# The last stage of a two-block model: for three of eight tiles GpSimd applies the inverse root and the norm weights

### What does this kernel compute?

```python
def rmsnorm(x, w=None):
    xf = x.astype(jnp.float32)
    y = xf * lax.rsqrt(jnp.mean(xf * xf, axis=-1, keepdims=True) + NORM_EPS)
    if w is not None:
        y = y * w.astype(jnp.float32)
    return y.astype(x.dtype)

def second_block(x, c, ...):
    ...
        h2 = modulate(rmsnorm(x, norm2_w[l]), shift2, scale2)
        ffn = hierarchical_moe(h2, w_group[l], b_group[l], w_expert[l], b_expert[l], w1[l], w3[l], w2[l])
        x = x + gate2[:, None, :] * ffn.astype(x.dtype)
    return rmsnorm(x, final_norm_w)

def reference(...):
    x = first_block(...)
    return second_block(x, ...)
```

### What was edited?

For tiles 2, 4 and 6 VectorE takes the inverse root as before but leaves out the product. GpSimd, behind all its gathers, does that product in two passes over the tile: one multiplies by the inverse root, a scalar for each partition, the other by the norm weights. VectorE keeps tiles 0, 1, 3, 5 and 7. The semaphore `normed` becomes two, one for each engine, and the queue of SyncE waits for the one that belongs to the tile; the order of the stores stays.

```diff
--- before.py
+++ after.py
@@ -2987,13 +2987,22 @@
         inv = sb("fin_inv", [P, TT])
         w = sb("fin_w", [P, D])
         gathered = [sem(f"fin_gathered{s}") for s in range(DEEP)]
-        loaded, first, gated, added, squared, meaned, rooted, inverted, normed, stored = (
+        loaded, first, gated, added, squared, meaned, rooted, inverted, scaled, stored = (
             sem("fin_" + n) for n in ("loaded", "first", "gated", "added", "squared", "meaned",
-                                      "rooted", "inverted", "normed", "stored"))
+                                      "rooted", "inverted", "scaled", "stored"))
+        normed = [sem("fin_normed_dve"), sem("fin_normed_pool")]
         block = ctx.enter_context(nc.Block())
 
         @block.gpsimd
         def _(pool):
+            def scale(t):
+
+                pool.wait_ge(inverted, t + 1)
+                pool.wait_ge(loaded, 16)
+                pool.tensor_scalar(m.res[:, t, :], m.res[:, t, :], inv[:, t:t + 1], None, ALU.mult).then_inc(scaled, 1)
+                pool.wait_ge(scaled, t // 2)
+                pool.tensor_tensor(m.res[:, t, :], m.res[:, t, :], w[:], ALU.mult).then_inc(normed[1], 1)
+
             for t in range(TT):
                 s = t % DEEP
                 if t >= DEEP:
@@ -3003,6 +3012,8 @@
                     pool.indirect_dma_start(y[j][s][:], None, d["y_rows"],
                                             bass.IndirectOffsetOnAxis(ap=m.slot[:, j, t:t + 1], axis=0)
                                             ).then_inc(gathered[s], 16)
+            for t in range(2, TT, 2):
+                scale(t)
 
         @block.vector
         def _(dve):
@@ -3014,8 +3025,9 @@
                 dve.wait_ge(rooted, t + 1)
                 dve.reciprocal(inv[:, t:t + 1], std[:, t:t + 1]).then_inc(inverted, 1)
                 dve.wait_ge(inverted, t + 1)
-                dve.scalar_tensor_tensor(m.res[:, t, :], m.res[:, t, :], inv[:, t:t + 1], w[:], ALU.mult,
-                                         ALU.mult).then_inc(normed, 1)
+                if t % 2 or t == 0:
+                    dve.scalar_tensor_tensor(m.res[:, t, :], m.res[:, t, :], inv[:, t:t + 1], w[:], ALU.mult,
+                                             ALU.mult).then_inc(normed[0], 1)
 
             dve.wait_ge(loaded, 16)
             for t in range(TT):
@@ -3054,7 +3066,10 @@
         def _(sp):
             sp.dma_start(w[:], d["final_norm_w"].partition_broadcast(P)).then_inc(loaded, 16)
             for t in range(TT):
-                sp.wait_ge(normed, t + 1)
+                if t % 2 or t == 0:
+                    sp.wait_ge(normed[0], (t + 1) // 2 + 1)
+                else:
+                    sp.wait_ge(normed[1], t // 2)
                 sp.dma_start(out[:, t, :], m.res[:, t, :]).then_inc(stored, 16)
             sp.wait_ge(stored, 16 * TT)
```

### What did one profiled run look like?

How to read it: one execution, slowest core, us unless ns; L and a number is a source line. 1 busy time by engine, 2 the same in 40 slices (tenths; PEclk the granted TensorE clock), 3 DMA queues, 4 the chain that set the end, 5 groups by cost and what they waited for, 6 DMA issues and landing times. The chain is left out here.

```text
span 3369.3 us, 40566 instructions
## 1 busy us (share of the span) xinstructions
PE 3091.4 (92%) x14608; PEld 2224.1 (66%) x14608; DVE 1526.0 (45%) x1980; ACT 1153.9 (34%) x1666; POOL 1116.7 (33%) x573
## 2 busy tenths in 40 slices
PE   8999999989999989999899997999985999999992
PEld 5666666458888878864444445999644777777772
DVE  4444444331111111366301343445336777777774
ACT  3333333011111122321211222333213777777773
POOL 1100110224334434410001122223100788878884
PEclk9999999999999999999899998999996999999996
DMA  2000001211111132274300013000205999999995
GB/s 95 26 20 20 20 32 51 100 45 43 50 50 50 62 115 98 93 266 146 126 25 7 32 60 148 14 14 26 113 23 196 343 368 374 370 369 370 373 370 206
DMA packets 116291, 446.95 MB, mean 133 GB/s; under 512 B 14658, under 2 KB 15618, under 8 KB 111314
## 3 DMA queue, kind: packets, MB, share of 16 engines
q1 hardware_dynamic: 102740, 393.66, 31.7%
q0 software_dynamic: 7984, 28.66, 2.6%
q10 hardware_dynamic: 5456, 23.10, 1.7%
HBM read 401.18 MB, written 44.10 MB: 132 GB/s over the span
## 5 line engine op out<-in xcount | busy, mean ns | idle before, releaser
L2921 DVE TENSOR_TENSOR moe_w_low<-moe_raw_up,moe_w_high 128x1024 fp32r<-128x1024 f32 x288 | 436.8, 1555 | 156.0 <-ACT moe_w_high L2861 156.0
L2784 POOL TENSOR_TENSOR moe_w_low<-moe_raw_down,moe_w_high 128x1024 fp32r<-128x1024 f32 x144 | 417.0, 2930 | 148.9 <-ACT moe_w_high L2871 148.9
L2861 ACT ACTIVATE moe_w_high<-moe_raw_up 128x1024 fp32r<-128x1024 f32 x288 | 304.6, 1061 | 187.7 <-PE ps L2824 110.4
L91 PE MATMUL ps<-x1T_high,w_up_high 128*128 128x512 f32 x704 | 274.7, 390 | 3.5 <-PEq L3144 3.5
L91 PE MATMUL ps<-x1T_low,w_up_high 128*128 128x512 f32 x704 | 274.5, 390 | 0.0
L91 PE MATMUL ps<-x1T_high,w_up_low 128*128 128x512 f32 x704 | 274.3, 390 | 0.0
L2839 PE MATMUL ps<-moe_w_high,moe_x_high 128*128 128x512 f32 x576 | 229.2, 398 | 4.2 <-DVE moe_x_low L2952 4.2
L2841 PE MATMUL ps<-moe_w_high,moe_x_low 128*128 128x512 f32 x576 | 225.9, 392 | 0.0
L2840 PE MATMUL ps<-moe_w_low,moe_x_high 128*128 128x512 f32 x576 | 225.4, 391 | 0.0
L801 POOL TENSOR_TENSOR w_up_high<-w_up,consts 128x1024 fp32r<-128x1024 f32 x44 | 83.4, 1895 | 382.9 <-PE ps L91 285.5
L446 DVE TENSOR_REDUCE top<-ps 128x1 f32<-128x256 f32 (+7 forms) x128 | 91.0, 753 | 240.3 <-PE ps L342 240.1
(11 more groups left out here) (452 smaller groups left out, 6182.6 us busy)
## 6 DMA issues: line engine op xcount, KB each, us to landing
moe_raw_up<-in_w SPq DMA_DIRECT2D x288, 512.0 KB, 9.3
moe_raw_down<-in_w SPq DMA_DIRECT2D x144, 512.0 KB, 6.4
w_ada<-in_w_ada SPq DMA_DIRECT2D x48, 512.0 KB, 5.2
w_up<-in_ffn_w_up SPq DMA_DIRECT2D x22, 1024.0 KB, 4.8
w_down<-in_ffn_w_down SPq DMA_DIRECT2D x44, 512.0 KB, 3.5
y_rows<-xT ACTq DMA_DIRECT2D x36, 512.0 KB, 8.3
qkv_raw<-in_attn_w SPq DMA_DIRECT2D x22, 512.0 KB, 3.5
y_rows<-zero_rows SPq DMA_DIRECT2D x1, 8192.0 KB, 27.8
```

Of the source, the lines that this page charges most:

```text
L91: ins = pe.matmul(out, stationary, moving, start=start and n == 0, stop=stop and n == last)
L2784: pool.tensor_tensor(w_low[:, down_slot(k)], raw_down[:, k], w_high[:, down_slot(k)].bitcast(F32), ALU.subtract).then_inc(down_low, 1)
L2861: act.activation(w_high[:, up_slot(n)], raw_up[:, n], ACT.Copy).then_inc(up_high, 1)
L2921: dve.tensor_tensor(w_low[:, up_slot(n)], raw_up[:, n], w_high[:, up_slot(n)].bitcast(F32), ALU.subtract).then_inc(up_low, 1)
```

### What were the times without the change?

| what | value |
|---|---|
| median of 3 runs | 3373.82 us (3372.82 to 3375.2) |
| time of the profiled execution | 3371.12 us |
| its span from first to last instruction | 3369.3 us |
| busy, TensorE matmuls | 3091.4 us (92%) |
| busy, VectorE (DVE) | 1526.0 us (45%) |
| busy, ScalarE (ACT) | 1153.9 us (34%) |
| busy, GpSimd (POOL) | 1116.7 us (33%) |
| first gather of the last stage | 3323.11 us after the start |

### Did it help?

| | before | after |
|---|---|---|
| median of 11 runs each | 3374.2 us | 3382.84 us |
| span of the profiled execution | 3369.3 us | 3380.5 us |
| first gather of the last stage | 3323.11 us | 3327.15 us |
| last stage, from its first gather to the end of the span | 46.19 us | 53.35 us |

What follows compares the result with a forecast made beforehand. The prediction took VectorE to set the pace in the last stage. It summed -2.56 + 1.0 + 1.4 + 1.0 = +0.8 us to no change, 3374.6 us, range 3371.5 to 3379.0.

Steps and rivals of the forecast that it cites:

- the price of sharing: Last stage, VectorE beside GpSimd: some three operations slowed by 0.33 us before tile 6's inverse, giving back about 1.0 us.
- the freed time: Last stage, VectorE: without the products of tiles 2 and 4, tile 6's inverse comes 2.56 us sooner.
- The last tile: End of last stage: tile 6's two GpSimd passes take 4.5 us, 1.4 more than VectorE's 3.13 us before.
- The stores: End of last stage: the last two stores leave one right behind the other, costing an estimated 1.0 us.
- The other side: Last stage: GpSimd's passes and VectorE hold each other up, passes take 4 us or more, time 3382 us; slower 0.05.

### Why was the prediction wrong?

The main cause: with the products of three tiles on GpSimd, VectorE's operations on two tensors and GpSimd's pass over two tensors shut each other out. VectorE's operations became longer by 4.5 us in all (one took 3.37 us instead of 1.28), and 3.6 of that goes with this pass. With GpSimd's pass over two tensors left out the excess was 0.9 us and the last stage 47.1 us, against 53.4 with the change and 46.2 before; 2.4 us of that difference are the pass itself, missing behind the last tile. With no product on GpSimd at all the excess was 0.05 us. The second cause is the end: tile 6's two passes on GpSimd and the stores behind them cost 3.6 us, which went when that tile alone was put back on VectorE. The kernel became slower by some 8.4 us, and 7.2 of that is seen in the length of the last stage. The other 1.2 lie within the interval (5.4 to 11.1 us) and aren't explained.

The step that failed is the price of sharing, put at 1.0 us and measured at 4.5. Next to it stands the freed time, counted in full at 2.56 us, of which 1.88 came back as waits on ScalarE. With these two steps wrong, tile 6's inverse root came 3.9 us later, where the forecast had it 1.6 earlier.

Term by term, as forecast and as measured between the two traces:

| step | forecast, us | measured, us |
|---|---|---|
| products of tiles 2 and 4 off VectorE, ahead of tile 6's inverse | -2.56 | -2.56 + 1.88 of new waits |
| VectorE's operations beside GpSimd | +1.0 | +4.5 |
| tile 6 in two GpSimd passes instead of 3.13 us of VectorE work | +1.4 | +2.24 |
| the last two stores closer together | +1.0 | +1.26 |
| sum | +0.8 | +7.3 (with 0.2 won at the first gathers, 7.1) |

- **The freed time.** The forecast took the whole of two products as won, since the chain of waits ran along VectorE almost without a break. Such a chain tells that VectorE was hardly ever idle, not how close behind the next limit is. ScalarE starts to weigh the next tile only after the root of the last, and needs 1.14 us for it; while VectorE had a product of 1.28 us to do, that was hidden. With the product gone, VectorE waits 0.94 us. With the product left out for three tiles and nothing put in its place on GpSimd, the stage went from 46.2 to 45.2 us: 1.0 won of 3.84 taken away.
- **Sharing.** This was the term most in error. It took some three operations of VectorE as slowed by 0.33 us each. The count was right (0.80, 2.09 and 1.50 us in the trace), the price was not. It was the difference between the average of 288 subtractions of an earlier stage, that of the experts, and the average of the additions of this stage; but more than half of those subtractions were not disturbed at all. The prediction turned that average into a price of one meeting. A meeting with the pass over two tensors costs about what is left of the pass: with 2.29 us of it left an operation took 2.09 longer, with 1.69 left 1.50 longer. GpSimd loses too: its pass of 2.34 us took 3.27 where VectorE was at work first. The trace before the change told it, in the minimum, median and maximum (ns) of the line of those subtractions: half of them lie within 8 ns of the shortest, and the longest takes more than twice as long.

```profile
L2921 DVE TENSOR_TENSOR moe_w_low<-moe_raw_up,moe_w_high x288: 1207/1215/2842, 2582.2 to 3289.1; 128x1024 fp32r<-128x1024 f32 x144
```

- **The last tile.** The forecast put down 4.5 us for its two passes on GpSimd; they took 5.2, with 0.2 of waits and issue. The scalar pass was priced at 1.90 us by a pass with a broadcast operand, which is another instruction; in the last tile it took 2.84. With tile 6 alone back on VectorE the stage was 49.8 us, 3.6 less than with the change, which is this term and the next.
- **The stores.** That the last two now leave one right behind the other was put at 1.0 us, and it came about as forecast (1.26). The stretch from the last product to the end of the span is 3.0 to 3.1 us when the last two stores are apart and 4.3 to 4.4 when one follows the other.
- **The other side.** The prediction's case for slower named 3382 us and put it down to GpSimd's passes and VectorE holding each other up, with passes of 4 us or more, until the three tiles run one behind the other on GpSimd. The holding up is right, but no pass took more than 3.27 us, and the queue on GpSimd wasn't there: it was idle for 2.9 and 4.1 us ahead of its second and third tile. So that the time fits (3382.8) is in good part luck. The case had no chance of its own, only a share in the 0.05 given to slower, and the range ended at 3379.0, below it.

The Trainium skill, in "SBUF — State Buffer", section "Who interferes with whom", states that a VectorE instruction with two inputs in SBUF contends with a GpSimd instruction that reads SBUF, and that whoever issues first keeps the shared ports for its whole instruction. For the pass with two tensors the trace agrees (3.37 us instead of 1.28). For the scalar pass it does not, and the measurement decides: two-input operations that began 0.85 us and 2.23 us into a pass of 2.85 us took 1.34 and 1.23 us, and the pass was no longer for it.

### What carries over to other kernels?

Before work goes from VectorE to GpSimd to relieve it, see whether both will read two tensors at that time: then price a meeting by the longest operations of a line, not by its mean. See also what another engine does while the work to be removed runs, since that is the next wait. And the last tile of a stage should stay on the engine that is quickest with one tile: here one product takes 1.28 us on VectorE and 5.2 us in two passes on GpSimd.

### What did the runs show of the hardware that was not expected?

- GpSimd's pass with a scalar for each partition takes 2.84 us for 128 x 1024 in float32, whether one or two large VectorE operations run beside its later part; its pass over two tensors takes 2.34 with none beside it. The Trainium skill, in "GPSIMD Engine Reference", section "Engine selection", has it the other way: two-input work about twice as slow as on VectorE, one-input work roughly at line rate. The traces of this case agree for two inputs (2.34 us against 1.22 for an addition on VectorE) and disagree for the one-input form, and the measurement decides.
- The scalar pass seems to shut VectorE out only at its start. In each of four traces an addition that came right as a pass got going took 2.02 us instead of 1.22. Operations that came 0.85 us after a pass had begun on a free VectorE took 1.34 us, their usual time within 0.06. One that came 0.84 us after a pass whose start VectorE had held up took 1.53 instead of 1.28, which fits a start that came that much later. Why only the start, no run tells.
- The pass over two tensors did not hold up VectorE's small operations on one input: an inverse of 0.16 us ran in the midst of such a pass, at its usual length, and the product on two tensors right behind it took 2.78 us instead of 1.28. No large operation on one input ran beside such a pass.
